# Eight small experts in four blocks of two instead of two blocks of four

### Which function is being tuned?

```python
def hier_moe(x, ...):
    ...
    gates = jnp.sum(jax.nn.one_hot(expert_id, N_EXPERTS, dtype=F32) * w_sel[..., None], axis=1)

    def body(acc, e):
        wg, wu, wd, ge = e          # (1024, 256), (1024, 256), (256, 1024), (tokens,)
        h = jax.nn.silu(xt @ wg) * (xt @ wu)
        return acc + ge[:, None] * (h @ wd).astype(F32), None

    acc, _ = lax.scan(body, jnp.zeros(xt.shape, F32), (exp_w_gate, exp_w_up, exp_w_down, gates.T))
```

### What was edited?

The places 24 to 31 go in four blocks of two experts with 64 rows each, instead of two blocks of four with 32 rows each. There are nineteen blocks instead of seventeen, and the order is rewritten so that a single expert follows every second pair up to the end; the last block is a pair.

```diff
-FEW0 = 24
+FEW0 = 32
 QUARTER = 32
 BLOCKS = ([(0, 1), (2, 3)] + [(e,) for e in range(BIG0, BIG0 + NBIG)]
           + [(e, e + 1) for e in range(BIG0 + NBIG, FEW0, 2)]
           + [tuple(range(e, e + 4)) for e in range(FEW0, NE, 4)])
-TURN = [0, 1, 2, 8, 3, 9, 10, 11, 4, 5, 12, 13, 6, 14, 15, 7, 16]
+TURN = [0, 1, 2, 8, 3, 9, 10, 4, 11, 12, 5, 13, 14, 6, 15, 16, 7, 17, 18]
```

### What did one profiled run look like?

The page is one execution under the profiler, slowest core; times in us unless marked ns, Lnnn a source line. Parts: engine busy times, 40 slices in busy tenths (PEclk is TensorE's granted clock), DMA queues, the critical chain, the costliest instruction groups (busy, mean ns, idle before and its releaser), DMA issues.

```text
span 947.9 us, 13290 instructions
## 1 busy us (share of the span) xinstructions
PE 867.5 (92%) x4914; PEld 495.7 (52%) x4914; DVE 400.7 (42%) x1085; ACT 209.4 (22%) x503; POOL 165.0 (17%) x227
## 2 busy tenths in 40 slices
PE   5999999999999999899998999999899999982854
PEld 2444446555447554454544965557566556551521
DVE  1652388747457544454434432337841211110105
ACT  0321133221535233420111421121011111110102
POOL 0132310000126520231111200010111111110004
PEclk9999999999999999999999999999999999995987
DMA  9663042455770614751533063268899999998895
GB/s 350 270 139 72 34 121 84 165 211 152 282 306 1 267 61 153 276 179 59 212 129 133 2 226 130 112 246 352 344 418 408 393 422 424 424 422 343 330 373 199
DMA packets 43854, 218.61 MB, mean 231 GB/s; under 512 B 6925, under 2 KB 13589, under 8 KB 31296
## 3 DMA queue, kind: packets, MB, share of 16 engines
q1 hardware_dynamic: 33648, 188.56, 50.8%
q0 software_dynamic: 8128, 21.35, 7.1%
q10 hardware_dynamic: 2016, 7.86, 2.1%
HBM read 194.84 MB, written 27.68 MB: 235 GB/s over the span
## 4 chain that ended last, share of the span: by engine, by line
PE 83%; DMA 11%; DVE 2%; issue 1%; ACT 1%; POOL 1%; SPq 0%; ACTq 0%; POOLq 0%; DVEq 0%
PE banks L862 34%; PE banks L551 12%; PE banks L1241 7%; PE banks L563 5%; DMA arena<-in_exp_gu 5%; PE banks L892 3%; DMA arena<-in_ck_t 2%; PE banks L1222 2%; DMA arena<-in_x_t 1%; PE banks L545 1%; PE banks L1041 1%; DMA arena<-bias_scratch 1%; DMA arena<-xn_scratch,tok_idx 1%; PE banks L1030 1%; PE banks L1093 1%
## 5 line engine op out<-in xcount | busy, mean ns | idle before, releaser
L862 PE MATMUL banks<-arena 128*128 128x512 f32 (+1 forms) x816 | 352.2, 582 | 3.6 <-DVE arena L2310 3.0
L862 PEld LDWEIGHTS banks<-arena 128*128 128x128 f32 x816 | 151.7, 192 | 168.0 <-issue 162.3
L551 PE MATMUL banks<-arena 128*64 128x256 f32 (+2 forms) x1024 | 127.2, 404 | 29.2 <-DMA arena<-in_exp_gu 27.9
L551 PEld LDWEIGHTS banks<-arena 128*64 128x64 f32 (+2 forms) x1024 | 88.2, 147 | 72.3 <-issue 44.8
L1886 DVE TENSOR_TENSOR arena<-arena 128x16 f32<-128x16 f32 (+13 forms) x220 | 84.1, 382 | 85.9 <-ACT arena L1576 32.9
L563 PE MATMUL banks<-arena 128*64 128x512 f32 (+2 forms) x256 | 64.1, 613 | 8.3 <-ACT arena L1678 7.7
L1241 PE MATMUL banks<-arena 128*128 128x512 f32 x160 | 71.5, 597 | 0.0
L2619 DVE SCALAR_TENSOR_TENSOR arena<-arena,banks 128x256 f32<-128x256 f32 x17 | 7.1, 420 | 143.1 <-ACT arena L1673 143.1
L1717 POOL TENSOR_SCALAR arena<-arena 128x2 f32<-128x2 f32 (+5 forms) x35 | 7.7, 221 | 310.3 <-DVE arena L2082 116.7
L1843 POOL DMA_INDIRECT moe_scratch<-arena,out_idx x16 | 16.1, 1009 | 182.0 <-ACT arena L1683 182.0
L1241 PEld LDWEIGHTS banks<-arena 128*128 128x128 f32 x160 | 29.4, 190 | 33.7 <-issue 33.7
(11 more groups left out here) (312 smaller groups left out, 988.6 us busy)
## 6 DMA issues: line engine op xcount, KB each, us to landing
arena<-in_exp_gu SPq DMA_DIRECT2D x32, 2048.0 KB, 17.3
arena<-in_exp_dn SPq DMA_DIRECT2D x32, 1024.0 KB, 21.9
arena<-in_dense_w SPq DMA_DIRECT2D x14, 2048.0 KB, 9.8
arena<-in_ck_t SPq DMA_DIRECT2D x8, 1024.0 KB, 7.3
arena<-in_cv SPq DMA_DIRECT2D x8, 1024.0 KB, 6.3
arena<-in_cmk_t SPq DMA_DIRECT2D x8, 1024.0 KB, 6.9
arena<-in_cmv SPq DMA_DIRECT2D x8, 1024.0 KB, 5.3
arena<-in_x_rows SPq DMA_DIRECT2D x2, 2560.0 KB, 14.0
```

The costliest lines, as they stand in the source:

```text
L551: last = nc.tensor.matmul(moe_bank(2 + half)[r0:r0 + n, 0:FF], x[:, k, r0:r0 + n], w[:, k, half * FF:(half + 1) * FF], start=(k == 0), sto ...
L862: last = nc.tensor.matmul(ps[:, 0:n], lhs(i), rhs(i), start=(i == 0), stop=(i == k - 1))
```

### How fast was the old version?

| what | value |
| --- | --- |
| median of 3 runs | 952.05 us (951.84 to 953.39) |
| the profiled execution: its time, its span | 949.68 us, 947.9 us |
| TensorE busy | 867.5 us (92%) |
| line 551, gate and up products: busy, idle before them | 127.2 us, 29.2 us |
| line 563, down products: busy, idle before them | 64.1 us, 8.3 us |
| chain that ended last: TensorE, DMA | 83%, 11% |

### What did the forecast say?

The prediction took the kernel's end to be bound by the arrival of expert weights. Terms of -8.4 + 5 - 2.3, about -5.7 us, led to 946.3 us, with a range of 942.0 to 950.5 us.

### Faster or slower?

Run time stayed within half a per cent, up by 0.24%.

The changed kernel takes 953.29 us (median of 20 runs) beside 951.11 us for the kernel before: ratio 1.0024, 95% interval 1.0014 to 1.0035. The forecast was 946.3 us. In a later comparison of the same two kernels the ratio was 1.0001 (0.9986 to 1.0016). So the forecast gain of 5.7 us isn't there at all. A loss of 2.2 us shows in the first comparison (its interval reaches to 3.3 us) and none in the second.

What follows compares the result with a forecast made beforehand.

Steps and rivals of the forecast that it cites:

- forecast gain of 5.7 us: End of the kernel: by DMA it moves about 5.7 us earlier; TensorE's possible gain of 7.3 us is larger, so 5.7 decides.
- weights land about 8.4 us earlier: Around the first late block of four: pairs keep DMA engines full to the last weight, recovering 8.4 us of lost full-rate transfer.
- Two more loads of down weights: Ahead of the last gate-and-up load: 2 MB more at 419 to 424 GB/s delays it by about 5 us.
- A shorter last block: After the last gate-and-up load: its products take a pair's 7.08 us instead of 9.43 us, 2.3 us less.
- Two more blocks: TensorE in late blocks: four pairs for two fours add 20.6 us, less than the 27.9 us of waits that could go.
- The strongest slower way: Late pairs: short waits bring half clock, about 3.4 us more each, 13.6 us in all, about 960 us; chance of slower 0.06.

### Why was the prediction wrong?

**The main cause.** The weights arrive when the slowest of the 16 DMA engines has done its part, and that engine had hardly paused in the kernel before. Blocks of two therefore had next to nothing to win back from it. In the kernel before, the four late loads were issued at 881.24 us, while the last packet of the loads queued ahead of them ended on the slowest engine at 881.19 us; new packets began at 882.20 us, and all engines were at work by 883.4 us. So the slowest engine stood still for 1.0 to 2.2 us. The fastest engine had been done at 865.6 us. The prediction read the mean share of the engines (0.50, 0.26 and 0.57 in three stretches of 5 us) as 8.4 us that all of them lost. Most of it was the time by which the others were ahead. Runs that changed only how the rows of the blocks reach the engines bear this out: when the 16 completions of a load lay 21.3, 16.2, 9.7 and 2.7 us apart, the hole in the mean share of the kernel with blocks of four was 11.6, 9.2, 6.2 and 3.0 us, and the time in which no weight packet moved was 1.3, 1.0, 1.5 and 1.1 us.

**The step that failed: "weights land about 8.4 us earlier".** From the start of the expert stage (its first gate-and-up product) to the last weight's landing it was 251.6 us before (916.1 - 664.47) and 248.1 us after (914.4 - 666.26): 3.5 us earlier. 1.0 to 2.2 us of these are the pause of the slowest engine. The first packets of the four late loads were slow besides, most of them 1.1 to 1.3 us where others of their 16 KB took 0.61 us, which may be some 0.6 us more; the rest I have not traced.

**The other terms held.** Two more loads of down weights ahead of the last gate-and-up load were to cost 5 us: that load was complete 11.1 us ahead of the last weight before and 5.3 us after, so they cost 5.8 us. A shorter last block was to give 2.3 us: from the last gate-and-up load to the end of the down products it was 15.0 us before and 12.6 us after, 2.4 us. The sum as measured is -3.5 + 5.8 - 2.4 = -0.1 us instead of -8.4 + 5 - 2.3 = -5.7 us, and the stage took 255.4 us instead of 255.5 us.

**TensorE was not the cause by itself, though its sum is nearly the same.** Two more blocks made TensorE busy for 19.7 us more in the stage (20.6 us were forecast), and waits for weights of 21.5 us went away (27.9 to 6.4 us). But with 14 us of products left out in the four blocks before the last, the changed kernel took 954.59 us, and not less than the 952.14 us that it took in full beside it: its waits for weights grew from 6.4 to 18.1 us. The work fits into time that would have been waiting.

**Half clock cost little here.** The strongest slower way, four pairs at half clock for 13.6 us, didn't come about: one pair, behind a wait of 4.44 us, took 8.81 us instead of 7.08 us, in stretches whose mean granted clock was 0.92 and 0.74.

**Why the engines part.** With the indexed gathers and scatters replaced by plain copies of 64 rows (128 for a block of four), the 16 completions of a late load lay 3 to 8 us apart instead of 16 us, so the indexed rows part the engines. A block's real rows fill its slots from the lowest up, and an empty slot costs a packet of 4 bytes (9 ns) where a real row has 4 KB (159 ns). The Trainium skill, page "DMA: Bandwidth & Descriptors", section "The descriptor swizzle", gives for a transfer to 128 partitions the engine as 8 x (partition // 64) + (partition // 4) mod 8. If indexed rows go by that too, an estimate from the tokens of each expert and those two durations lets the gap grow by some 12 to 16 us between the 14th and the 28th gate-and-up load, depending on which gathers and scatters are counted; it grew by 14.5 us before and 14.0 us after the change. With each half block's rows put eight slots apart the same estimate gives 18 to 21 us, and 18.0 us (fours) and 20.0 us (pairs) were measured; with real rows and empty slots mixed it gives 7 to 11 us, and 8.1 and 9.4 us were measured. That this is the assignment is a fit and not shown.

**Blocks of four against pairs, in every placing of the rows.** Rows eight slots apart: 953.07 us with fours, 956.39 us with pairs. Plain copies: 956.5 and 961.4 us. Real rows and empty slots mixed: 949.56 and 953.39 us. As they were: 951.11 and 953.29 us, and 951.34 and 952.14 us in a second comparison. Pairs are never ahead, whether the 16 completions of a load lie 3, 10, 16 or 21 us apart. These differences aren't the price of pairs in the stage alone: in the profiles the stage began 0.5 to 2.0 us later with pairs each time, and with plain copies pairs also had a lower rate (382 instead of 388 GB/s). In the runs where fours were ahead by more, I have not settled each part of the difference.

**What stays open.** The expert stage itself is as long as before (255.4 us after 255.5 us), so the 2.2 us of the first comparison lie outside it: in the profiles the stage began 1.8 us later and the part behind it was 0.4 us longer. Why the stage begins later wasn't found. A half-clock stretch near 517 us was 3.4 or 6.8 us long in profiles of either kind, so it explains no steady loss; yet the stage began later in all six profiles with pairs (666.3 to 667.7 us) than in the four with fours (664.5 to 665.8 us). The second comparison of the times shows no difference (ratio 1.0001). It was not shown either that pairs gain when the engines are put in step without slowing the transfers: mixing the rows closed the gap between the first and the last engine by a third only (15.6 to 10.9 us).

### What carries over to other kernels?

A mean share of DMA engines below 1 is not by itself idle time that can be won back: here 8.4 us of it held a pause of 1.0 to 2.2 us. Before pricing such a hole, look at the completions of the loads on either side of it, first and last of the 16: where a consumer waits for a whole load, only the time in which the last engine has nothing to do counts. And where blocks are part empty, check how their rows fall on the slots: here their placing alone changed the gap between the first and the last engine from 16 us to 10 or 21 us.

### What was not expected of the hardware?

- The 16 parts of one 2 MB load, issued by one instruction, completed up to 18 us apart behind stretches with a mean share of 1.0; with plain copies in place of the indexed rows they lay 3 to 8 us apart.
- A wait long enough for the queues to run dry put the engines back in step: from 16.0 us apart to 2.1 us at the next load.
- With plain copies of rows in place of indexed ones the engines delivered 388 instead of 415 GB/s, at the same full share over the same 130 us of the kernel with blocks of four.
